# Where VectorE evicts an attention step's weighted values: behind or ahead of that step's modulation passes

**Profiler page.** One profiled execution on the slowest core, in us unless ns is written; L12 is line 12 of the kernel. 1 busy time (PEld: TensorE's weight loads), 2 busy tenths in 40 slices (PEclk: granted clock), 3 DMA queues, 4 the chain that ended last, 5 costly groups with the idle time before them and its releaser, 6 DMA issues.

```text
span 3129.2 us, 33675 instructions
## 1 busy us (share of the span) xinstructions
PE 2951.6 (94%) x13372; PEld 1532.3 (49%) x13372; DVE 1245.7 (40%) x2423; ACT 779.8 (25%) x1367; POOL 81.2 (3%) x156
## 2 busy tenths in 40 slices
PE   7999989998999989999999998999999998999998
PEld 3556555655555555654444454444443434444442
DVE  1455564675124457583346663111112533111112
ACT  3223444332022245231334102010002123010011
POOL 0000000000000000000000000000000000000000
PEclk9999999999999999999999999999999999999999
DMA  6222221123113323333111025999996224999997
GB/s 264 74 92 73 76 88 62 64 81 115 67 54 105 127 81 119 97 129 138 61 54 54 15 83 215 410 421 421 421 421 277 81 77 168 409 421 421 422 421 291
DMA packets 90525, 584.46 MB, mean 187 GB/s; under 512 B 10177, under 2 KB 10177, under 8 KB 29217
## 3 DMA queue, kind: packets, MB, share of 16 engines
q1 hardware_dynamic: 69696, 502.56, 40.1%
q0 software_dynamic: 20704, 80.16, 8.0%
HBM read 580.58 MB, written 2.10 MB: 186 GB/s over the span
## 4 chain that ended last, share of the span: by engine, by line
PE 84%; DVE 8%; ACT 5%; issue 2%; DMA 1%; DVEq 0%; SPq 0%; POOL 0%; ACTq 0%
PE BIG L748 46%; PE PJ L748 20%; PE BIG L1423 4%; PE PJ L1021 3%; PE PT L1000 3%; PE BIG L983 2%; PE BIG L987 1%; DVE SPILL L1854 1%; ACT ARENA L1584 1%; ACT ARENA L1574 1%; DVE STAT L2002 1%; PE PT L748 1%; PE PT L1399 1%; DMA ARENA<-in_bias_b 0%; DMA W<-in_units 0%
## 5 line engine op out<-in xcount | busy, mean ns | idle before, releaser
L748 PE MATMUL PJ<-HT,W 128*128 128x512 f32 (+1 forms) x1792 | 647.5, 515 | 22.6 <-ACT ARENA L1556 11.0
L748 PE MATMUL BIG<-ARENA 128*64 128x512 f32 (+1 forms) x2368 | 474.5, 465 | 4.8 <-DVE ARENA L2305 2.5
L748 PEld LDWEIGHTS PJ<-HT,W 128*128 128x128 f32 x1792 | 337.1, 193 | 278.8 <-issue 240.2
L748 PEld LDWEIGHTS BIG<-ARENA 128*64 128x64 f32 (+1 forms) x2368 | 236.3, 166 | 230.8 <-issue 224.0
L748 PE MATMUL BIG<-HT,W 128*128 128x512 f32 (+1 forms) x768 | 323.4, 582 | 7.2 <-DVE CONST L2048 3.2
L748 PE MATMUL BIG<-ARENA,W 128*128 128x512 f32 (+1 forms) x768 | 289.7, 539 | 1.5 <-ACT ARENA L1738 1.5
L748 PE MATMUL BIG<-W,ARENA 128*64 128x512 f32 (+1 forms) x1280 | 282.0, 573 | 0.9 <-DVE ARENA L2186 0.9
L1584 ACT ACTIVATE ARENA<-PT 128x512 f32<-128x512 f32 (+1 forms) x280 | 150.0, 571 | 467.4 <-PE PT L1000 466.1
L2334 DVE SCALAR_TENSOR_TENSOR XC<-BIG,MOD,XC 128x512 f32<-128x512 f32 x128 | 90.2, 747 | 379.4 <-PE BIG L1423 379.4
L748 PEld LDWEIGHTS BIG<-HT,W 128*128 128x128 f32 x768 | 147.6, 193 | 180.7 <-issue 167.4
L1854 DVE CUSTOM_DVE_ANT_0 SPILL<-W,VEC 128x1024 bf16<-128x1024 f32 x168 | 215.2, 1281 | 7.7 <-DMA W<-in_mod_rows 1.6
(11 more groups left out here) (254 smaller groups left out, 2180.4 us busy)
## 6 DMA issues: line engine op xcount, KB each, us to landing
ARENA<-in_exp_w SPq DMA_DIRECT2D x168, 1024.0 KB, 18.2
W<-in_exp_w SPq DMA_DIRECT2D x144, 1024.0 KB, 16.9
W<-in_units SPq DMA_DIRECT2D x89, 1024.0 KB, 4.9
HT<-in_exp_w SPq DMA_DIRECT2D x72, 1024.0 KB, 22.0
W<-in_mod_rows POOLq DMA_DIRECT2D x128, 512.0 KB, 3.8
ARENA<-in_bias_b POOLq DMA_DIRECT2D x16, 448.0 KB, 6.3
XC<-in_x SPq DMA_DIRECT2D x1, 3072.0 KB, 10.0
W<-in_mod_vectors POOLq DMA_DIRECT2D x2, 1024.0 KB, 7.1
```

The source lines that it names most:

```text
L748: ins = pe.matmul(out, lhsT, rhs, start=start, stop=stop)
```

**Starting point.**

- measured time: 3131.98 us median (3130.93 to 3137.39)
- profiled execution: 3131.21 us, span 3129.2 us, mean granted clock 0.987
- busy share of TensorE (PE): 94%, 2951.6 us
- busy share of VectorE (DVE): 40%, 1245.7 us
- busy share of ScalarE (ACT): 25%, 779.8 us
- modulation passes, L1854, each 1281 ns mean: 168 in all, 215.2 us
- evictions of O, L1963, median 291 ns: 120, from 110.1 to 1430.2 us
- VectorE idle ahead of those, until TensorE's L1021 ended: 136.4 us, 50 times

**Computes.**

```python
def layer(x, cx, c_silu, cctx_silu, norm_w, ada_w, ada_b, w_in, w_out, ...):
    mod = c_silu @ ada_w + ada_b
    mod_c = cctx_silu @ ada_w + ada_b
    shift, scale, gate = jnp.split(mod, 3, axis=-1)
    hx = rmsnorm(x, norm_w) * (1 + scale[:, None, :]) + shift[:, None, :]
    px = split_cols(hx @ w_in)
    ya, yca = global_gqa(...)            # 8 heads, all keys and the context
    yb, ycb = neighbourhood_attn(...)    # 8 heads, with a bias table
    yc_, ycc = window_gqa(...)           # 8 heads, a band and a sink logit
    ux = jnp.concatenate([ya, yb, yc_], axis=-1) * jax.nn.silu(px[9])
    x = x + gate[:, None, :] * (ux @ w_out)
    # the context goes the same way where a later layer needs it
```

**Patch.** In the list of the work, the item O of a step moves from behind the step's modulation passes, the load of the second modulation vectors and the clock matmuls to ahead of them. All engines follow the same list, so TensorE's clock matmuls now come behind the matmuls of O, too.

```diff
@@ -162,13 +162,13 @@
             order.append(("E", n + 1))
         order += slots[n]
         if n >= 0:
+            order.append(("O", n))
             at = n + (STEPS[0] if layer else 0)
             order += [("mod", x) for x in range(len(MOD_OPS)) if mod_step(x) == at]
             if MODS_SECOND == at:
                 order.append(("vectors", 1))
             if not slots[n]:
                 order.append(("clock", 2))
-            order.append(("O", n))
     return steps, order
```

**After the run.** The edit hardly moved the run time (+0.45%).

The changed kernel took 3142.08 us (median of 11 runs, 3136.7 to 3145.48), the kernel before 3126.6 us beside it (median of 11 runs, the first three of which gave the 3131.98 us above). The ratio over all these runs is 1.0045, 95% interval 1.0033 to 1.0056; the two medians alone would give 1.0050. It is slower by about 14 us. The profiled execution took 3145.29 us, span 3143.2 us, mean granted clock 0.985, against a span of 3129.2 us before.

The account below looks back on a forecast made before the run. TensorE was taken as the bound in the attention stretch. From 3131.98 us, 15 us lost against 11 gained, plus about 1 us a layer for the clock matmuls, gave a predicted 3137 us, range 3122 to 3153.

Parts of the forecast that it names:

- behind one pass the maxima come about 0.2 us later, behind two 1.5 us: On VectorE, passes between eviction and next maxima start a step's softmax 1.5 us later with two, about 0.2 with one.
- 52 us of delay for the softmax chain, 35 steps of 1.5 us: Of about 48 two-pass steps, 35 taken as not already backed up, giving 52 us of delay for the softmax chain.
- 3 delays in 10 reach TensorE, 15 us lost in its waits against 11 us gained: Guess that 3 in 10 softmax delays reach TensorE, 15 us lost; its eviction waits, about 11 us, mostly go.
- the clock matmuls behind the output matmuls, about 1 us a layer: On TensorE, clock matmuls now behind the output matmuls act in the last pair's steps alone: about 1 us a layer.
- The strongest way to the other side: Slack swallows nearly all delays and the 11 us of waits go: about 3122 us; chance 0.25 for faster by over 0.2%.

**Why the prediction had the direction, and sized the loss too small.**

The prediction was 3137 us against 3131.98, slower by 0.16%, in a range of 3122 to 3153. (Its terms, 15 us lost, 11 gained and 2 for the clock matmuls, make 3138.) The measured ratio of 1.0045, on the same base, is 3146 us: in the range and on the forecast side, but a loss nearly three times the forecast one. The range reached from 10 us faster to 21 us slower, so it says little that the time lies in it. The path from the passes to the maxima to TensorE's waits was foreseen; the clock and a queue, named below, were not.

**The main cause of the loss**: VectorE's modulation passes, 1.28 us each, moved from behind the step's projections, where VectorE only waited for the values, into the gap between the eviction and the next row maxima, which feed the softmax. In steps with two passes they overrun that gap. With the eviction ahead only in the 52 steps with two passes the kernel took 1.0040 times the time of before; with it ahead only in the other 68 it took 1.0006 (0.9995 to 1.0016). With the passes moved on behind the maxima, the eviction still early and the bias tables loaded sooner, it took 0.9974, while with the bias tables loaded sooner and the passes left between eviction and maxima it took 1.0022. In the profiled executions 7.6 of the 14 us lost are longer waits of TensorE, and 6.2 us are matmuls that took longer.

**Step: behind one pass the maxima come about 0.2 us later, behind two 1.5 us.** The first held, the second was too high. The traces give the time from the end of a step's scores to the end of its maxima. It grew from 2.31 to 2.54 us in the mean over 61 steps behind one pass, so by 0.23 us, and from 2.99 to 4.07 over the 52 behind two, so by 1.08 us. The run with only the steps of fewer than two passes changed lost nothing that can be measured.

**Step: 52 us of delay for the softmax chain, 35 steps of 1.5 us.** By the same reading the maxima came 56 us later in sum behind two passes, and 14 us behind one, 70 us in all. That the forecast 52 us is near these 56 is luck: it had too few steps (35, where 52 steps have two passes) and too much for each. Of the delay, 36.1 us show as idle time of ScalarE ahead of the exponentials (61.8 to 97.9).

**Step: 3 delays in 10 reach TensorE, 15 us lost in its waits against 11 us gained.** TensorE's 11.7 us of waits for the eviction did go (11 us were forecast, from a slightly shorter stretch). The net of all its waits is +7.6 us, so the others grew by 19.3 us, not 15. That is near 3 in 10 of the 70 us, but the 3 in 10 was a guess, and part of the 19.3 us came by the two ways named below, the queue and the clock matmuls.

**What was missing: the granted clock.** The sum counted waits alone. The other 6.2 us of the 14 are matmuls that took longer: 13372 of them were busy for 2957.8 us instead of 2951.6. At a change of neighbourhood pairs in layer 1, after a stop of 3.74 us, four groups of matmuls took 6.30 us where they take 3.40 after a stop of 1.15. The granted clock was 0.50 there, the lower of the clock's two levels, 1.2 GHz instead of 2.4, and 1.00 before. So a stop can be paid for twice. The Trainium skill, "TensorE: Matmul & The Clock Gate", Part 1, says that the throttled level is the default and that activity releases it; the trace agrees, as TensorE was busy for all of the 6.30 us at 0.50, and then ran at 1.00. The timed runs point the same way: the mean granted clock was 0.9855 over the 11 runs of the changed kernel (0.984 to 0.988), and 0.988 over the 52 runs of the kernel before beside the experiments (0.986 to 0.991). Which of the changed kernel's stops made the clock fall is not shown.

**What was also missing: a queue behind the passes.** GpSimd issues the bias tables' loads of a neighbourhood pair behind a load of modulation rows that waits for the step's last pass. At that change of pairs the tables' loads were issued at 1028.32 us for 1026.05. With these loads sooner in the queue the long stop was gone, and the change cost 0.29% (1.0022 / 0.9993) instead of 0.45%. So about a third of the loss seems to hang on it, but the intervals, about 0.11% to either side of each ratio, don't put that share clear of nothing.

**Step: the clock matmuls behind the output matmuls, about 1 us a layer.** With them left ahead the kernel still took 1.0030 (1.0018 to 1.0042), and TensorE's waits shrank by only 1.5 us, which fits a forecast of about 2 us in all. The timed runs can't separate it from nothing.

**The strongest way to the other side**, that the slack swallows the delays and only the 11 us of gain are left, did not come true in the change. With the eviction ahead only in the steps with fewer than two passes the slack did swallow the delay (1.0006), but nothing was gained: 10.5 us of TensorE's waits for the eviction stayed. With the passes behind the maxima and the bias tables loaded sooner both came true: none of these waits was left, and the kernel was 0.26% faster than before. That the two layers would differ was not foreseen: from its first scores to those of layer 1, layer 0 gained some 3 us (it began at 91.99 us for 91.33 and ended at 920.73 for 922.85), and layer 1 lost some 17.

**What to carry to other kernels.**

Filler work that nothing in the step needs belongs where its engine waits for something long. When an item is moved ahead of the filler, look at what now stands behind the filler: here it was the head of the next softmax. The gap there (1.5 us in the step shown, from the end of the output matmuls to the end of the scores) is to be measured against what now has to fit into it: the eviction and the filler, 0.3 + 1.3 us with one pass, 0.3 + 2.7 us with two. Other queues may wait for the filler too, such as a DMA queue, and they shift with it; and a longer stop of TensorE may cost more than its own length, since the clock may fall behind it.

**What the runs showed of the hardware.**

How long TensorE stops does not by itself decide whether the clock falls. At the change from the neighbourhood pairs to the next kind, TensorE waited for the same operation of a norm on ScalarE (L1556) in both kernels, 2.76 us before and 2.98 us after. The 96 matmuls behind it took 10.98 us before and 12.61 us after, by the timeline of TensorE before and after:

```profile
1106.91 10.98 PE L748 MATMUL PJ<-W,HT 128*128 128x128 f32 x96 [2.76 <-ACT ARENA L1556]
```

```profile
1113.30 12.61 PE L748 MATMUL PJ<-W,HT 128*128 128x128 f32 x96 [2.98 <-ACT ARENA L1556]
```

The windows over these stretches show it (us, busy us of PE, PEld, DVE, ACT, POOL, then the granted clock, the DMA share and GB/s), before and after:

```profile
1107.00:1118.00 11.00, 11.00 (x100) 10.88 (x102) 1.77 (x3) 2.98 (x4) 0.00 (x0) 1.00 0.01 1
```

```profile
1113.00:1126.00 13.00, 12.70 (x98) 12.58 (x100) 1.76 (x3) 3.37 (x5) 0.00 (x0) 0.87 0.01 1
```

The clock stayed at full in one and fell in the other, for 1.63 us of the difference. The 0.22 us between the two stops did not decide it. In the kernel before with nothing but the bias tables' loads put sooner, the stop was 2.75 us, and the clock fell all the same:

```profile
1100.74 12.61 PE L748 MATMUL PJ<-W,HT 128*128 128x128 f32 x96 [2.75 <-ACT ARENA L1556]
```

The other way round, a stop of 3.56 us some 20 us later was followed by 16 matmuls in 10.06 us in the changed kernel, and in 7.13 us, at a granted clock of 1.00, in the kernel in which VectorE's order alone was changed. That kernel's runs took between 3130.34 us (granted clock 0.989) and 3148.34 us (0.982). So one execution's profile is not enough for differences of this size.
